# Dilated attention with a modulation beside it: column groups that hold quarters of the columns, and turned copies ahead of later scores on two engines

### Which function is being tuned?

```python
def dilated_mixer(h, w_in):          # 6 heads of width 128, 3 groups of dilation
    for g, (window, dil) in enumerate(DIL_GROUPS):
        qkv = (h @ w_in[:, base:base + 3 * MIXER_WIDTH]).reshape(B, T, 3, DIL_HEADS, DIL_HEAD_DIM)
        q, k = partial_rope(qkv[:, :, 0], pos), partial_rope(qkv[:, :, 1], pos)
        o, lse = dilated_group(q, k, qkv[:, :, 2], window, dil)
    ...
    wts = jax.nn.softmax(jnp.stack(lses, axis=0), axis=0)
...
for l in range(DEPTH):               # DEPTH 2; w_ada[l] is 1024 x 6144
    mod_l = (silu_c @ w_ada[l] + b_ada[l])
    mod_c = (silu_cc @ w_ada[l] + b_ada[l])
```

### What does the change do?

In the modulation each of the four column groups now takes the whole contraction for a quarter of the step's 512 columns (two quarters of each layer's 256). The second matmul and its copy are gone. ScalarE copies 128 x 128 instead, and four stores write the rows. VectorE and ScalarE follow a second list, `taken`, in which the turned copies of unit x + 1 stand ahead of the score of unit x + 3; TensorE keeps `order`.

```diff
-                sel = sb(st, "sel", [P, 2])
-                parts4 = hrow[0][:, 0:2 * AW]
-                m_row = [hrow[1][0:2, j * 2 * AW:(j + 1) * 2 * AW] for j in range(1)]
+                HW = AW // 2
+                m_row = [hrow[0][:, j * HW:(j + 1) * HW] for j in range(2)]
...
-                        beside = [("ada", c), ("sum", c)]
+                        beside = [("ada", c)]
...
+                taken = list(order)
+                for i, f in enumerate(taken):
+                    if f[0] == "turn" and ("score", f[1] + 2) in taken[:i]:
+                        at_ = taken.index(("score", f[1] + 2))
+                        taken.insert(at_, taken.pop(i))
...
-                        elif what == "sum":
-                            Q.wait_ge(*sum_got.at(a))
-                            Q.dma_start(mods[:, :, a * AW:(a + 1) * AW].rearrange("k v n -> v k n"),
-                                        m_row[0].rearrange("v (k n) -> v k n", k=2)).then_inc(*row_out.up(a))
+                        if what == "ada":
+                            Q.wait_ge(*ada_got.at(a))
+                            if a:
+                                Q.wait_ge(*row_out.at(a - 1))
+                            for j in range(4):
+                                k, lo = j // 2, a * AW + j % 2 * HW
+                                Q.dma_start(mods[k, :, lo:lo + HW], m_row[a % 2][32 * j:32 * j + 2, :]).then_inc(
+                                    *row_out.up(a if j == 3 else None))
...
                             for k in range(2):
                                 T.wait_ge(*wa_got[k].at((k, a)))
-                                for half in range(2):
-                                    for j in range(4):
-                                        ins = T.matmul(bank[32 * j:32 * j + 32, k * AW:(k + 1) * AW],
-                                                       cz[:, 4 * half + j, :], wa[k][:, 4 * half + j, :],
-                                                       start=half == 0, stop=half == 1)
+                            for t in range(KT):
+                                for j in range(4):
+                                    ins = T.matmul(bank[32 * j:32 * j + 32, 0:HW], cz[:, t, :],
+                                                   wa[j // 2][:, t, j % 2 * HW:(j % 2 + 1) * HW],
+                                                   start=t == 0, stop=t == KT - 1)
                             ins.then_inc(*ada_mm.up(a))
-                        elif what == "sum":
-                            bank = bank_of(f)
-                            T.wait_ge(*ada_got.at(a))
-                            T.matmul(bank[0:2, :], sel[:], parts4, start=True, stop=True).then_inc(*sum_mm.up(a))
...
-                    for f in order:
+                    for f in taken:
                         what, a = f
-                        if what in ("qk", "v", "ada", "sum"):
+                        if what in ("qk", "v", "ada"):
...
-                            if a:
-                                S.wait_ge(*sum_mm.at(a - 1))
-                            S.copy(parts4, bank).then_inc(*ada_got.up(a))
-                        elif what == "sum":
-                            S.wait_ge(*sum_mm.at(a))
-                            if a:
-                                S.wait_ge(*row_out.at(a - 1))
-                            S.copy(m_row[0], bank[0:2, :]).then_inc(*sum_got.up(a))
+                            if a >= 2:
+                                S.wait_ge(*row_out.at(a - 2))
+                            S.copy(m_row[a % 2], bank[:, 0:HW]).then_inc(*ada_got.up(a))
...
-                    for what, a in order:
+                    for what, a in taken:
```

More of the change, by code:

```diff
@@ L1094, in dilated @@
                 v_mm, v_got = sig("dil.v_mm"), sig("dil.v_s")
-                ada_mm, ada_got, sum_mm, sum_got = sig("ada_mm"), sig("ada_parts"), sig("ada_sum_mm"), sig("ada_rows")
+                ada_mm, ada_got = sig("ada_mm"), sig("ada_rows")
                 c_wide, row_out = sig("ada_c"), dma("ada_row_out")
@@ L1142, in dilated @@
                             del beside[:m]
-                shared = [f for f in order if f[0] in ("qk", "v", "ada", "sum")]
+                shared = [f for f in order if f[0] in ("qk", "v", "ada")]
                 place = {f: (SHARED[i % 2], shared[i - 2] if i >= 2 else None) for i, f in enumerate(shared)}
@@ L1152, in bank_of @@
                         what, key = last_user
-                        T.wait_ge(*{"qk": qk_got, "v": v_got, "ada": ada_got, "sum": sum_got}[what].at(key))
+                        T.wait_ge(*{"qk": qk_got, "v": v_got, "ada": ada_got}[what].at(key))
                     return PS[:, bank, :]
+                taken = list(order)
[3 more added lines that the diff above has]
+                        taken.insert(at_, taken.pop(i))
                 def load_ada(k, c):
@@ L1273, in vector @@
                     V.memset(cz[:], 0.0).then_inc(*c_wide.up())
-                    for j in range(4):
-                        V.tensor_copy(sel[32 * j:32 * j + 32, :], ident[32 * j:32 * j + 32, 32 * j:32 * j + 2]).then_inc(
-                            *c_wide.up())
                     V.wait_ge(*c_wide.last())
```

### What did one profiled run look like?

One profiled execution on the slowest core, in us unless ns is written; L12 is line 12 of the kernel. 1 busy time (PEld: TensorE's weight loads), 2 busy tenths in 40 slices (PEclk: granted clock), 3 DMA queues, 4 the chain that ended last, 5 costly groups with the idle time before them and its releaser, 6 DMA issues. The chain is left out here.

```text
span 3851.8 us, 35194 instructions
## 1 busy us (share of the span) xinstructions
PE 3533.9 (92%) x14276; PEld 1993.8 (52%) x14276; DVE 937.6 (24%) x1828; ACT 845.2 (22%) x1596; POOL 101.9 (3%) x108
## 2 busy tenths in 40 slices
PE   7998998998999998797999999768999889999995
PEld 5654655656545455444444444356666444444442
DVE  3311222112131444432100001053444221000012
ACT  3222111112242344421011110052333201100102
POOL 0000000000000000000000000000000001000000
PEclk9999999999999999997999999959999889999997
DMA  6131344445501000046999998512110579999993
GB/s 202 60 99 32 78 140 139 121 136 173 183 0 31 14 17 6 17 162 226 333 368 340 332 341 333 176 61 58 41 34 1 190 270 333 344 334 336 339 332 132
DMA packets 276774, 661.04 MB, mean 172 GB/s; under 512 B 34078, under 2 KB 187806, under 8 KB 260158
## 3 DMA queue, kind: packets, MB, share of 16 engines
q1 hardware_dynamic: 263870, 614.63, 46.2%
q0 software_dynamic: 12736, 44.06, 3.0%
HBM read 609.00 MB, written 46.91 MB: 170 GB/s over the span
## 5 line engine op out<-in xcount | busy, mean ns | idle before, releaser
L205 PE MATMUL PS<-W,hT 128*128 128x512 f32 x2048 | 903.1, 594 | 5.5 <-DVE hT L2714 4.1
L205 PEld LDWEIGHTS PS<-W,hT 128*128 128x128 f32 x2048 | 385.2, 191 | 466.7 <-issue 460.1
L205 PE MATMUL PS<-W,e_aT 128*128 128x512 f32 x1024 | 450.3, 592 | 1.5 <-ACT e_aT L2705 1.5
L205 PE MATMUL PS<-hT,WB 128*128 128x512 f32 (+2 forms) x864 | 365.8, 582 | 17.6 <-DMA sinT<-in_c_dil_sin 6.0
L2725 DVE TENSOR_TENSOR hT<-hT,PS 128x512 f32<-128x512 f32 x64 | 44.0, 688 | 1078.7 <-PE PS L205 1078.7
L205 PEld LDWEIGHTS PS<-W,e_aT 128*128 128x128 f32 x1024 | 189.9, 190 | 217.2 <-issue 215.2
L205 PEld LDWEIGHTS PS<-hT,WB 128*128 128x128 f32 (+1 forms) x864 | 163.9, 193 | 214.5 <-issue 182.4
L205 PE MATMUL PS<-W,OT 128*128 128x512 f32 x320 | 143.3, 608 | 18.0 <-DMA W<-in_na_w_out 9.1
L2615 POOL DMA_INDIRECT hT<-h_dram,idx x64 | 60.6, 946 | 3509.7 <-DVE idx L2483 2327.8
L205 PE MATMUL PS<-hT,ws 128*128 128x384 f32 (+1 forms) x384 | 141.8, 527 | 8.4 <-DMA ws<-in_na_w_in 8.4
L205 PEld LDWEIGHTS PS<-WB,hT 128*128 128x128 f32 x1248 | 140.7, 192 | 7.8 <-issue 7.2
(11 more groups left out here) (430 smaller groups left out, 3943.9 us busy)
## 6 DMA issues: line engine op xcount, KB each, us to landing
W<-in_moe_w_gate SPq DMA_DIRECT2D x64, 2048.0 KB, 9.1
W<-in_moe_w_up SPq DMA_DIRECT2D x64, 2048.0 KB, 8.6
W<-in_moe_w_down SPq DMA_DIRECT2D x64, 2048.0 KB, 8.9
y_dram<-hT SPq DMA_DIRECT2D x64, 512.0 KB, 9.4
WB<-in_w_in_b SPq DMA_DIRECT2D x56, 512.0 KB, 6.0
OT<-in_w_ada SPq DMA_DIRECT2D x24, 1024.0 KB, 5.3
hT<-in_w_ada SPq DMA_DIRECT2D x24, 1024.0 KB, 8.2
ws<-in_na_w_in SPq DMA_DIRECT2D x24, 512.0 KB, 5.4
```

The costliest lines, as they stand in the source:

```text
L205: ins = T.matmul(out_ap, a, b, start=j == 0, stop=j == n - 1)
```

### How long did it take before?

| what | value |
|---|---|
| median of 3 runs | 3851.98 us |
| lowest, highest | 3849.8, 3853.44 us |
| the profiled execution, its time | 3853.62 us |
| its span in the profile | 3851.8 us |
| TensorE matmul busy (PE) | 3533.9 us, 92% |
| VectorE (DVE), ScalarE (ACT) busy | 937.6 us, 845.2 us |
| granted TensorE clock, mean over the span | 0.95 |

### What happened to the run time?

The kernel now needs 1.5% less time.

| what | before | after |
|---|---|---|
| median | 3851.21 us (4 runs) | 3795.01 us (4 runs) |
| lowest, highest | 3849.8, 3853.44 us | 3794.0, 3795.61 us |
| ratio after to before, 95% interval | | 0.9853 [0.9836, 0.987] |
| span of the profiled execution | 3851.8 us | 3793.8 us |

What follows compares the result with a forecast made beforehand. TensorE was taken to set the pace in the dilated stage, 415 to 985 us, so its own work and waits count. Gains 26 + 5 + 18 + 11 less 3 and 2 give 55 us: 3797 us, range 3770 to 3828.

Steps and rivals of the forecast that it cites:

- Two gains that add: Dilated stage: turned copies (26 + 5 us) and second matmul (18 + 11 us) entered one sum as separate gains.
- Turned copies, 26 us of waits: Ten-block units: TensorE's six waits for ScalarE's copy, 30.1 us, shrink to some 0.6 us each, 26 us gained.
- Speed behind the long waits, 5 us: TensorE's records on PT ran slowly behind long waits; about 1.2 us each, four times, 5 us gained.
- Second matmul, 18 + 11 us less 2: Modulation: second matmul's work (18 us) and waits for parts (11 us) go; tail waits for both loads lose 2 us.
- 64 records in place of 32, 3 us lost: Modulation's first matmuls: half the columns need half the time, 2 us a step as before, plus 3 us in all.
- The way to a slower time: Modulation records still start 66 ns apart, 50 us more, and scores come late: about 3865 us; chance of slower 0.04.

### Why the forecast time was right, and which of its terms were not

The main cause: TensorE waited for two copies of ScalarE that stood behind an exponent in ScalarE's sequence, and the exponent waits for VectorE. One is the copy of the turned blocks (30.1 us of waits in the stage, nearly all in four steps with ten blocks), the other the copy of the modulation's partial sums, the parts (13.7 us, in other steps). The change ends both waits, the first by reordering and the second by having no second matmul, and the kernel is 56 us faster.

- **Two gains that add: wrong.** The forecast counted 31 us for the turned copies and 29 us for the second matmul as separate terms, and did not see that both copies stand behind one exponent. With the new modulation alone the kernel took 3834.0 us, 16 us faster, and 28.6 us of waits for the turned copy stayed. With ScalarE's turned copies alone ahead, 3840.17 us, it was 15 us faster: in four ten-block steps TensorE now waited 4.3 us for the parts. These two alone come to 31 us; together they gave 56 us (3793.83 us). With VectorE's turned copies ahead too, and the old modulation, the kernel took 3888.58 us, 39 us slower: TensorE waited 65.7 us for the parts, and its busy time for the same work in the stage grew by 14 us (458.4 to 472.4, granted clock 0.93 for 0.95). The sum came out because the change removes both waits.
- **That the waits share one cause: shown.** With the old modulation and the second matmul kept, the turned copies ahead, and the parts copied first of all on ScalarE, the kernel took 3804.25 us, 51 us below its runs of before; the waits for the parts were 2.4 us and those for the turned copy 1.4 us. So order alone gives most of the gain. Its ratio of 0.9865 [0.9848, 0.9881] and the change's 0.9853 [0.9836, 0.987] overlap, so no run shows that the second matmul had to go as well.
- **Turned copies, 26 us of waits: right in size beside the new modulation**, 28.7 us measured. It is ScalarE's place that counts: with the new modulation and ScalarE alone ahead the kernel took 3793.83 us, with VectorE alone 3835.28 us. VectorE's half brings nothing here, and with the old modulation it cost: 39 us slower than before with it, 15 us faster without.
- **Speed behind the long waits, 5 us: too small.** The 324 records of the product with the values took 6.5 us less, and all matmuls that are in both kernels, the modulation's left out, about 13 us less (an estimate from the busy times: 36.4 - 27.8 + 4.4). With the old modulation kept and both copies taken ahead of the exponent, the same matmuls as before, the second ones included, took 445.9 us where they took 458.4, at a granted clock of 0.98 for 0.95. Before, the granted clock was 0.72 in a stretch of 12.3 us that held a wait of 7.2 us, and 16 such records behind it took 3.15 us; after, 1.95 us. The product with the values in the stage (busy us, mean ns), before and after:

```profile
L205 PE MATMUL PS<-vg,PT 128*128 128x128 f32 x324 | 48.4, 311 | 0.0
L205 PE MATMUL PS<-vg,PT 128*128 128x128 f32 x324 | 41.9, 282 | 4.1 <-ACT OT L421 4.1
```

The stretch with the wait of 7.2 us, before (window, length, busy us and records of PE, PEld, DVE, ACT, POOL, granted clock, DMA share, GB/s):

```profile
519.70:532.00 12.30, 5.14 (x31) 4.39 (x28) 6.32 (x10) 2.58 (x6) 0.00 (x0) 0.72 0.53 171
```

- **Second matmul, 18 + 11 us less 2: near in sum, not in its parts.** The forecast counted 18 of 24 steps and 2 us for the loads. All of its busy time of 27.8 us and 13.7 us of waits went, 41.5 us, but the waits for the modulation's columns near the stage's end grew by 12.4 us (8.0 to 20.4), which leaves 29.1 us. A wait of 4.1 us for ScalarE's scaled output is new; it was gone again when VectorE kept its old order.
- **64 records in place of 32, 3 us lost: near in size, for another reason.** Each of the first 19 steps took 1.88 us; the 32 records took 1.86 us in steps without a wait in them. The way to a slower time, records that start 66 ns apart, as the forecast took those of twice the columns to do (58 ns by 1.86 us for 32), did not come: four records started every 0.11 us, 27 ns each. The Trainium skill (TensorE: Matmul & The Clock Gate, section "Wait — 56ns, not 53.3ns?") gives about 25 ns as the closest start to start of small matmuls; the 27 ns here lie just above it. No run here has narrower pieces that would show whether it binds. The loss of 4.4 us (48.3 to 52.8 us, by their lines' busy time) is in the last five steps, behind waits for columns or for ScalarE, where the 64 records took 2.4 to 3.5 us. One of them, behind a wait of 2.6 us, ran at a granted clock of 0.52, near the lower level of 1.2 GHz (same columns as above):

```profile
868.71:872.18 3.47, 3.47 (x65) 3.09 (x65) 0.00 (x0) 0.00 (x0) 0.00 (x0) 0.52 0.02 5
```

- **Not foreseen: 4.7 us given back later.** The terms as measured come to 62 us (28.7 + 13 + 29.1 - 4.1 - 4.4), and the stage ends 62.7 us earlier, but the span only 58.0 us. That the forecast of 55 us came so near to the 56 measured is in part luck: its term for speed was 8 us too small, and nobody had counted these 4.7 us and the new wait of 4.1 us. In a later stage the same 1571 records of TensorE took 324.0 us where they took 319.0. Busy times of that stretch before, in the same columns:

```profile
1397.70:1770.00 372.30, 319.04 (x1571) 190.62 (x1569) 162.72 (x381) 142.87 (x284) 0.00 (x0) 0.93 0.20 71
```

After, and with the old modulation and the parts copied first:

```profile
1334.30:1711.30 377.00, 324.02 (x1571) 194.01 (x1569) 162.87 (x381) 143.02 (x284) 0.00 (x0) 0.91 0.19 70
1344.80:1717.10 372.30, 319.00 (x1571) 190.78 (x1569) 162.71 (x381) 142.85 (x284) 0.00 (x0) 0.93 0.20 71
```

The granted clock was 0.91 for 0.93 over that stretch. In the profiles at hand it goes with the new modulation and not with the earlier start: the four profiled kernels that have it took 376.9 to 378.0 us there at 0.90 or 0.91, the four with the old one 372.2 to 374.3 us at 0.93, though one of these starts the stretch 53 us earlier than the kernel before. Why the clock is granted less there no run tells.

### What carries over to other kernels?

When an engine that works in order holds several results that the bounding engine wants, look for the one instruction there that waits for somebody else, and list everything behind it. Taking one copy out from behind it can just move the bounding engine's wait to the next such copy, and even lengthen it: here the two edits alone gave 16 and 15 us, both together 56 us. Count the gain for the whole set, and do not credit one edit with its own waits. A reorder on a second engine should be tried by itself: here VectorE's reorder brought nothing, and with the old modulation the kernel was 39 us slower with it and 15 us faster without.

### What did the runs show of the hardware?

Halving the columns of a matmul in four column groups of 32 halved the time of a float32 record: at a granted clock of 1.00, 32 records of 256 columns took 1.86 us a step (517.93 to 519.79 us before) and 64 of 128 columns 1.88 us (513.48 to 515.36 us after), weight loads included. A fixed time for the start of each record would have shown as a longer step; at 128 columns and some 29 ns a record none shows. Behind a wait of 2.6 us, at 0.52, the same 64 records took 3.47 us.
